# Start of a hybrid attention block: small loads moved, first token block cut in three, last weight slot by token, gate columns ahead of the query convolution

**Trace summary.** The page is one execution under the profiler, slowest core; times in us unless marked ns, Lnnn a source line. Parts: engine busy times, 40 slices in busy tenths (PEclk is TensorE's granted clock), DMA queues, the critical chain, the costliest instruction groups (busy, mean ns, idle before and its releaser), DMA issues.

```text
span 430.6 us, 5119 instructions; the slowest of 8 cores (418.9 to 430.6 us)
## 1 busy us (share of the span) xinstructions
PE 409.0 (95%) x2019; PEld 333.9 (78%) x2019; DVE 275.2 (64%) x311; ACT 221.2 (51%) x257; POOL 99.1 (23%) x68
## 2 busy tenths in 40 slices
PE   6899979999999999699997999999999899999996
PEld 5688858888888888488886789998555688888895
DVE  2361333634898225975059688636675999999991
ACT  3366551610122433120488687426635898887760
POOL 4051041020202202487229434444000000000000
PEclk9999989999999999899999999999999999999999
DMA  7999650031111117211047554484867999999941
GB/s 182 246 296 335 207 190 13 2 97 49 50 49 49 50 49 245 77 70 50 0 146 234 206 191 158 165 321 147 290 242 249 312 319 345 342 322 312 354 185 49
DMA packets 22144, 77.45 MB, mean 180 GB/s; under 512 B 2756, under 2 KB 3156, under 8 KB 22120
## 3 DMA queue, kind: packets, MB, share of 16 engines
q1 hardware_dynamic: 21816, 76.77, 54.0%
q0 software_dynamic: 304, 0.35, 0.5%
HBM read 76.52 MB, written 0.52 MB: 179 GB/s over the span
## 4 chain that ended last, share of the span: by engine, by line
PE 71%; DVE 13%; DMA 9%; SPq 3%; issue 2%; ACT 2%; DVEq 0%
PE PS L429 6%; PE PS L430 6%; PE PS L431 6%; DMA W_raw<-w_slots 6%; PE PS L820 5%; PE PS L822 4%; PE PS L821 4%; DMA xT<-x_by_dim 4%; PE PS L443 3%; PE PS L444 3%; PE PS L442 3%; PE PS L687 3%; PE PS L694 3%; PE PS L689 3%; PE PS L688 3%; DVE W_lo L410 2%
## 5 line engine op out<-in xcount | busy, mean ns | idle before, releaser
L893 ACT ACTIVATE W_hi<-W_raw 128x1024 fp32r<-128x1024 f32 x113 | 117.1, 1058 | 82.0 <-PE PS L431 21.8
L410 DVE TENSOR_TENSOR W_lo<-W_raw,W_hi 128x1024 fp32r<-128x1024 f32 x84 | 100.0, 1241 | 33.9 <-ACT W_hi L893 33.3
L410 POOL TENSOR_TENSOR W_lo<-W_raw,W_hi 128x1024 fp32r<-128x1024 f32 x29 | 72.9, 2521 | 124.4 <-ACT W_hi L893 124.4
L429 PE MATMUL PS<-W_hi,actT_hi 128*128 128x512 f32 x128 | 50.6, 396 | 3.9 <-DVE em_col L1341 3.9
L430 PE MATMUL PS<-W_lo,actT_hi 128*128 128x512 f32 x128 | 50.6, 395 | 0.0
L431 PE MATMUL PS<-W_hi,actT_lo 128*128 128x512 f32 x128 | 50.5, 394 | 0.0
L820 PE MATMUL PS<-W_hi,h_hi 128*128 128x512 f32 (+1 forms) x96 | 36.6, 381 | 1.4 <-DVE W_lo L410 1.4
L822 PE MATMUL PS<-W_hi,h_lo 128*128 128x512 f32 (+1 forms) x96 | 35.9, 374 | 0.0
L821 PE MATMUL PS<-W_lo,h_hi 128*128 128x512 f32 (+1 forms) x96 | 35.7, 372 | 0.0
L429 PEld LDWEIGHTS PS<-W_hi,actT_hi 128*128 128x128 f32 x128 | 24.4, 191 | 10.1 <-DVE q_aug L1337 4.3
L488 PE MATMUL PS<-W_hi,actT_hi 128*128 128x512 f32 x64 | 25.3, 396 | 4.0 <-DVE actT_lo L1160 4.0
(11 more groups left out here) (249 smaller groups left out, 777.6 us busy)
## 6 DMA issues: line engine op xcount, KB each, us to landing
W_raw<-w_slots SPq DMA_DIRECT2D x125, 512.0 KB, 6.6
X<-x SPq DMA_DIRECT2D x8, 512.0 KB, 13.7
xT<-x_by_dim SPq DMA_DIRECT2D x7, 512.0 KB, 10.3
W_raw<-w_slots SPq DMA_DIRECT2D x2, 256.0 KB, 4.8
g_ffn_bc<-g_ffn SPq DMA_DIRECT2D x1, 512.0 KB, 4.6
x_own<-x SPq DMA_DIRECT2D x1, 512.0 KB, 7.2
G_raw<-w_gates SPq DMA_DIRECT2D x1, 448.0 KB, 8.8
xT<-x_by_dim SPq DMA_DIRECT2D x1, 384.0 KB, 5.6
```

What stands on the lines that cost most here:

```text
L410: return engine.tensor_tensor(lo, raw(n), hi.bitcast(F32), ALU.subtract)
L429: pe.matmul(PS[:, t, :], actT_hi[:, k, tok], hi[:, cols], start=k == 0, stop=False)
L893: act.activation(parts(n)[0], raw(n), ACT.Copy).then_inc(hi_set, 1)
```

**Old kernel.**

- device time, median of 3: 430.03 us (430.03 to 431.54)
- profiled execution, its own time: 432.41 us
- its span on the slowest core (core 4): 430.6 us
- TensorE matmul busy: 409.0 us, 95%
- VectorE busy: 275.2 us, 64%
- ScalarE busy: 221.2 us, 51%
- GpSimd busy: 99.1 us, 23%
- DMA: 77.45 MB, mean 180 GB/s
- GpSimd's DMA queue (q0): 304 packets, 0.35 MB, 0.5% of 16 engines' span
- SyncE's DMA queue (q1): 21,816 packets, 76.77 MB, 54.0%

**Computes.**

```python
def hybrid_mixer(x, ...):                       # x is 1 x 1024 x 1024, f32
    proj = rms_norm(x, g_mix) @ w_in
    (qa, ka, va, fa, qb, kb, vb, ib, fb, ob, ga, gb) = split(proj)
    qa, ka = rms_norm(qa, g_q_fox), rms_norm(ka, g_k_fox)          # 8 heads of 64
    ya = fox_attention(qa, ka, va, log_sigmoid(fa + b_fox_f))      # causal, decay by the gate's cumulative sum
    qb, kb = split(silu(causal_conv4(concat([qb, kb]), conv_w) + conv_b))   # 4 heads of 128
    hb = mlstm_chunkwise(qb, kb, vb, ib + b_mlstm_i, log_sigmoid(fb + b_mlstm_f))
    yb = head_layer_norm(hb, g_mlstm_h) * sigmoid(ob)
    return (sigmoid(ga) * (ya @ w_fox_out) + sigmoid(gb) * (yb @ w_mlstm_out)) @ w_o

x = x + hybrid_mixer(x, ...)
x = x + (silu(h @ w_gate) * (h @ w_up)) @ w_down                   # h = rms_norm(x, g_ffn), d_ff 2816
```

**Modification.** Five things change. The five small constants (`taps`, `gate_bias`, `g_q_col`, `g_k_col`, `g_ml_bc`) are loaded by GpSimd after the root of the norms instead of at the start. `g_mix` is loaded from ScalarE's queue. The first x block comes in three pieces (256, 256 and 512 tokens) instead of two (256 and 768), and VectorE makes the hi part of the first piece. The last weight slot of the first pass is done token tile by token tile, and ScalarE splits the next three weight slots between the evacuations of tiles 3, 4 and 5 instead of ahead of all of them. VectorE copies the gate columns out of PSUM ahead of the 16 operations of the query convolution instead of behind them.

```diff
-EARLY = 2 * P
+X_CUTS = (0, 2 * P, 4 * P, SEQ)
+FIRST_CUTS = len(X_CUTS) - 1
 # TensorE, first pass (its first piece: three rounds of two matmuls, each behind its own wait)
+            pe.wait_ge(first_hi, 1)
+            pe.wait_ge(first_x, 1)
+            for t in early:
+                pe.matmul(PS[:, t, :], actT_hi[:, 0, t * P:(t + 1) * P], hi[:, 0:BLOCK], start=True, stop=False)
...
+            for s in range(3):
+                wait_split(pe, FIRST["va"] + s)
+                for i in range(1 if s == 0 else 0, 2):
+                    pe.wait_ge(act_lo, FIRST_CUTS + 2 * s + i)
+                    for t in range(TT):
+                        last = first_pass(s, i, t)
+                last.then_inc(slot_used, 1)
+            wait_split(pe, FIRST["va"] + 3)
+            pe.wait_ge(act_lo, FIRST_CUTS + KT - 1)
+            for t in range(TT):
                 for i in range(2):
...
+                    last = first_pass(3, i, t)
+                last.then_inc(pass_mm, 1)
 # ScalarE
+            act.dma_start(g_mix_col[:], g_mix).then_inc(gains_in, 16)
...
-            for n in range(4, 7):
-                split_hi(n)
...
                                scale=stat[:, 2, t:t + 1]).then_inc(evac, 1)
+                if 3 <= t < 6:
+                    split_hi(FIRST["kb"] + t - 3)
 # VectorE
+            dve.wait_ge(xT_part[0], 16)
+            dve.tensor_scalar(actT_hi[:, 0, early], xT[:, 0, early], g_mix_col[:, 0:1], None, ALU.mult).then_inc(first_x, 1)
...
             dve.tensor_tensor(qb_raw[:], PS[:, 1:1 + ML_HEADS, 0:PAST + P],
                               rstd_past[:].unsqueeze(1).to_broadcast([P, ML_HEADS, PAST + P]),
                               ALU.mult).then_inc(qb_step, 1)
-            for i in range(TAPS):
-                tap = TAPS - 1 - i
-                for j in range(ML_HEADS):
...
             dve.wait_ge(gate_turn, 1)
...
             dve.tensor_copy(negM_bc[:].rearrange("p h t -> p (h t)"), PS[:, 7, :]).then_inc(gate_out, 1)
+            for i in range(TAPS):
+                tap = TAPS - 1 - i
+                for j in range(ML_HEADS):
...
 # GpSimd
             pool.wait_ge(rooted, 1)
             pool.memset(kb[:, :, 0:PAST], 0.0).then_inc(kb_edge, 1)
             pool.wait_ge(cols_set, 2)
             for dst, src in ((taps[:], taps_in), (gate_bias[:], gate_bias_in), (g_q_col[0:FOX_DIM, :], g_q),
                              (g_k_col[:], g_k), (g_ml_bc[:], g_ml.partition_broadcast(P))):
                 pool.dma_start(dst, src).then_inc(consts_in, 16)      # stood ahead of lo(*unit("va"))
             lo(*unit("kb"))
 # SyncE
-            sp.dma_start(xT[:, 0, 0:EARLY], x_by_dim[:, 0, 0:EARLY]).then_inc(xT_first, 16)
-            sp.dma_start(g_mix_col[:], g_mix).then_inc(gains_in, 16)
-            sp.dma_start(xT[:, 0, EARLY:], x_by_dim[:, 0, EARLY:]).then_inc(xT_in[0], 16)
+            for c in range(FIRST_CUTS):
+                tok = slice(X_CUTS[c], X_CUTS[c + 1])
+                sp.dma_start(xT[:, 0, tok], x_by_dim[:, 0, tok]).then_inc(xT_part[c], 16)
```

More of the change, by code:

```diff
@@ L349, in hybrid_block @@
         xT_in = [sem(f"xT_in{k}") for k in range(KT)]
-        xT_first, w_first, first_hi, first_lo = sem("xT_first"), sem("w_first"), sem("first_hi"), sem("first_lo")
+        xT_part = [sem(f"xT_part{i}") for i in range(FIRST_CUTS)]
+        w_first, first_hi, first_lo, first_x = sem("w_first"), sem("first_hi"), sem("first_lo"), sem("first_x")
         gains_in, gates_in, real_in, consts_in = sem("gains_in"), sem("gates_in"), sem("real_in"), sem("consts_in")
@@ L474, in _ @@
             keep_warm(9)
-            for s in range(4):
-                n = FIRST["va"] + s
-                hi, lo = parts(n)
-                for i in range(2):
[L479 to L494, removed]
+            hi, lo = parts(FIRST["va"])
@@ new lines, in _ @@
+            early = range(X_CUTS[1] // P)
+            pe.wait_ge(first_hi, 1)
+            pe.wait_ge(first_x, 1)
+            for t in early:
+                pe.matmul(PS[:, t, :], actT_hi[:, 0, t * P:(t + 1) * P], hi[:, 0:BLOCK], start=True, stop=False)
+            pe.wait_ge(first_lo, 1)
+            for t in early:
+                pe.matmul(PS[:, t, :], actT_hi[:, 0, t * P:(t + 1) * P], lo[:, 0:BLOCK], start=False, stop=False)
+            pe.wait_ge(act_lo, 1)
+            for t in early:
+                pe.matmul(PS[:, t, :], actT_lo[:, 0, t * P:(t + 1) * P], hi[:, 0:BLOCK], start=False, stop=False)
@@ new lines, in first_pass @@
+            def first_pass(s, i, t):
+                hi, lo = parts(FIRST["va"] + s)
+                k = 2 * s + i
+                cols = slice(i * BLOCK, (i + 1) * BLOCK)
+                tok = slice(t * P, (t + 1) * P)
+                pe.matmul(PS[:, t, :], actT_hi[:, k, tok], hi[:, cols], start=k == 0, stop=False)
+                pe.matmul(PS[:, t, :], actT_hi[:, k, tok], lo[:, cols], start=False, stop=False)
+                return pe.matmul(PS[:, t, :], actT_lo[:, k, tok], hi[:, cols], start=False, stop=k == KT - 1)
@@ new lines, in _ @@
+            for c in range(1, FIRST_CUTS):
+                pe.wait_ge(act_lo, c + 1)
+                for t in range(X_CUTS[c] // P, X_CUTS[c + 1] // P):
+                    first_pass(0, 0, t)
+            for s in range(3):
[5 more added lines that the diff above has]
+                last.then_inc(slot_used, 1)
@@ L912, in _ @@
             act.wait_ge(gains_in, 16)
-            x_hi(0, slice(0, EARLY), xT_first)
-            x_hi(0, slice(EARLY, SEQ), xT_in[0])
+            for c in range(1, FIRST_CUTS):
+                x_hi(0, slice(X_CUTS[c], X_CUTS[c + 1]), xT_part[c])
             act.wait_ge(raw_in[RAW_AT[0]], 16)
@@ L1156, in x_lo @@
             def x_lo(k, tok):
-                part = k + 1 if k or tok.start else 0
-                dve.wait_ge(act_hi, part + 1)
                 dve.scalar_tensor_tensor(actT_lo[:, k, tok], xT[:, k % X_RING, tok], g_mix_col[:, k:k + 1],
                                          actT_hi[:, k, tok].bitcast(F32), ALU.mult, ALU.subtract).then_inc(act_lo, 1)
+            early = slice(0, X_CUTS[1])
+            dve.wait_ge(gains_in, 16)
+            dve.wait_ge(xT_part[0], 16)
+            dve.tensor_scalar(actT_hi[:, 0, early], xT[:, 0, early], g_mix_col[:, 0:1], None, ALU.mult).then_inc(first_x, 1)
             dve.wait_ge(first_hi, 1)
@@ L1165, in _ @@
                               ALU.subtract).then_inc(first_lo, 1)
-            dve.wait_ge(gains_in, 16)
-            x_lo(0, slice(0, EARLY))
-            x_lo(0, slice(EARLY, SEQ))
+            dve.wait_ge(first_x, 1)
+            x_lo(0, early)
+            for c in range(1, FIRST_CUTS):
+                dve.wait_ge(act_hi, c)
+                x_lo(0, slice(X_CUTS[c], X_CUTS[c + 1]))
             dve.wait_ge(hi_set, HI_COUNT[0])
@@ L1172, in _ @@
             for k in range(1, KT):
+                dve.wait_ge(act_hi, FIRST_CUTS - 1 + k)
                 x_lo(k, slice(0, SEQ))
@@ L1194, in _ @@
             lo(*unit("kb"))
-            dve.wait_ge(consts_in, 16 * 5)
-            dve.scalar_tensor_tensor(g_q_col[0:FOX_DIM, :], g_q_col[0:FOX_DIM, :], FOX_DIM ** -0.5, g_k_col[:],
-                                     ALU.mult, ALU.mult).then_inc(cols_set, 1)
             dve.wait_ge(rstd_mm, 1)
@@ L1215, in _ @@
             dve.wait_ge(z_set, 2)
+            dve.wait_ge(consts_in, 16 * 5)
             dve.wait_ge(z_lo_in, 16 * len(LO_ROWS))
@@ L1248, in _ @@
                                      ALU.mult, ALU.mult).then_inc(gate_v, 1)
+            dve.scalar_tensor_tensor(g_q_col[0:FOX_DIM, :], g_q_col[0:FOX_DIM, :], FOX_DIM ** -0.5, g_k_col[:],
+                                     ALU.mult, ALU.mult).then_inc(cols_set, 1)
             lo(*unit("ka", 0, 3))
@@ L1342, in _ @@
             dve.tensor_copy(negM_bc[:].rearrange("p h t -> p (h t)"), PS[:, 7, :]).then_inc(gate_out, 1)
+            for i in range(TAPS):
+                tap = TAPS - 1 - i
+                for j in range(ML_HEADS):
+                    dve.wait_ge(qb_step, max(1, 1 + ML_HEADS * (i - 1) + j + 1))
+                    src = qb_raw[:, j, tap:tap + P]
+                    if i == 0:
+                        dve.tensor_scalar(qb_acc[:, j, :], src, taps[:, j, tap:tap + 1], taps[:, j, TAPS:TAPS + 1],
+                                          ALU.mult, ALU.add).then_inc(qb_step, 1)
+                    else:
+                        dve.scalar_tensor_tensor(qb_acc[:, j, :], src, taps[:, j, tap:tap + 1], qb_acc[:, j, :], ALU.mult,
+                                                 ALU.add).then_inc(qb_step, 1)
             lo(*unit("vb", 2, 4))
@@ L1610, in _ @@
                                pattern=[[1, P]], channel_multiplier=-1).then_inc(const_set, 1)
[L1612 to L1615, removed]
             lo(*unit("va"))
-            pool.wait_ge(act_lo, KT + 1)
+            pool.wait_ge(act_lo, FIRST_CUTS + KT - 1)
             own_tok = slice(OWN * P, SEQ)
@@ L1626, in _ @@
```

(6 more changed lines are left out.)

**Estimate beforehand.** TensorE was taken to bound the kernel nearly everywhere. Core 4 went from 430.6 us, less 5.2, 3 and 1.3, to 421.1, core 3 to 421.7; with the slowest core near 422, it predicted 422.5 us, range 419.5 to 427.

**Effect.** Run time went down by 1.3%.

The kernel took 425.27 us in the median of four runs (423.09 to 426.1), beside 430.78 us for the kernel before on the same chip: a ratio of 0.9872 (95% interval 0.9838 to 0.9905), 5.5 us less. The forecast was 422.5 us with a range of 419.5 to 427. A ratio was taken against runs of the kernel before beside it, and need not be the quotient of the two medians given.

What follows compares the result with a forecast made beforehand.

Steps and rivals of the forecast that it cites:

- The step on the gate columns: Pass `vb` waits for gate columns behind the query convolution; copying them first takes 5.2 us off on cores that wait.
- The step on the start: TensorE waits 4.0 us for x; constants leaving the DMA queue there save 1 to 2 us on every core, 1.3 summed.
- The step on the gate rows: Late evacuations of `va` and the clock after them cost over 4 us; evacuation by token saves 3 us, core 4 alone.
- The sum: Core 4 to 421.1 us, core 3 to 421.7, core 5 near 421; slowest core near 422 us.
- dense weight loads: In later stages, where weight loads run densely, about 1 us of the gain was expected to be lost.
- The way to end slower: Constants issued at 48 us among `kb` weights delay GpSimd's lo parts and gate bias; new 2 us wait, 432 us; slower: 0.04.

**Why the prediction came out as it did.**

**The main cause.** What made the kernel faster is that VectorE copies the gate columns out of PSUM before the query convolution. Before, the pass `vb` could not enter its sixth bank until the convolution and then the copies were done, and four of eight cores stood still for it. Their stage from the first gate transpose to the first transpose of `ka` took 50.9 to 51.3 us, and 45.4 us after. This reordering alone, in the kernel before, took the time from 431.15 to 427.07 us, 4.1 us; undone in the kernel after, it cost 3.0 us (425.27 to 428.31). So it carries three to four of the 5.5 us.

**The step on the gate columns was right, and its price nearly.** The prediction said that core 4 waits 3.9 us, pays more for the lowered clock, and gets back 5.2 us; the stage shows 5.8 us on that core. It took core 3 to wait likewise, and it did (3.6 us). It didn't say why some cores wait and others don't. The convolution's 12 later operations took 9.1 us on the four cores that waited and 5.4 us on the other four, since a VectorE operation was held while GpSimd computed: five went through in 0.99 us between two splits of GpSimd, one in the 2.53 us of a split. With GpSimd's splits held until the convolution was over, and VectorE's order as before, the operations took 3.24 us, every core's stage 45.3 or 45.4 us, and the time was 426.69 us, against 427.07 us with the reordering. The two are one wait seen from two sides. The Trainium skill, in "SBUF — State Buffer", section "SBUF: two separate sides", describes the port pair that VectorE and GpSimd share as an exclusive lock held for a whole instruction, with the loser fully blocked. The trace agrees: the longest of the 12 took 2.5 us, a split's length, and the median 0.34 us.

**The step on the start had the right size and the wrong reason.** It gave 1.3 us to the constants leaving the DMA engines while x is awaited. The start did get shorter by that much: the first pass ends 1.2 us earlier in the mean of the cores. But with the constants put back at the start the time was 425.34 us, beside 425.27 us with them moved, and the gate rows ended only 0.3 us later. What changed is when the first matmul of the first pass starts: at 6.26 us in the mean before, at 4.93 us after, and at 5.09 us with the constants back. (The two other profiled kernels with the old start show 6.1 and 6.3 us, the three others with the new one 4.9 to 5.4 us.) On core 4 before, it waited for ScalarE's hi part, which came behind the load of `g_mix`, and for the lo part made from it; after, it starts on a hi part that VectorE makes. Which of the remaining edits carries it (x in three pieces, the hi part on VectorE, a matmul that no longer waits for the lo part, `g_mix` on ScalarE's queue) wasn't tried one by one and stays open.

**The step on the gate rows was right on core 4, and what it is worth in the time isn't settled.** It took 3 us off, on core 4 alone, for evacuations of `va` that no longer come late. From the end of the first pass to the end of the gate rows' matmuls core 4 took 12.9 us before and 8.3 us after, 4.6 us less. It wasn't alone: cores 5 and 6 waited for `va` too (1.4 and 0.6 us), and in the mean the stretch went from 9.3 to 8.3 us. With the last weight slot and ScalarE's three splits as before, and all else changed, the stretch took 9.1 us in the mean and the kernel 424.86 us, against 425.27 us with them changed; the two ran on different chips, and by the ratios to the kernel before (0.9909 and 0.9872, with intervals that overlap) this part could as well be worth 1.6 us. A wait that doesn't always fall on the slowest core doesn't move the maximum by its own length.

**The sum missed by 2.8 us.** It ended at 422 us for the slowest core and said 422.5 us for the time. First, it mixed two scales: in every run of the kernel after, the time is 1.8 us above the slowest core's span (424.72 and 422.9; 423.09 and 421.3), so 422 us of span is 423.8 us of time. (It also started from the profiled 430.6 us, while the slowest core of before had 429.2 us in the mean of eight later runs; that error went the other way and hid part of the miss.) Second, it followed the cores that were slow in one profile. It put core 4 at 421.1 us, core 3 at 421.7 and core 5 near 421, and they ended at 420.3, 417.6 and 420.2 us; core 3 had its last gate row 5.1 us earlier (64.4 to 59.3 us), where the sum gave its start 1.3 us. That the time still fell inside the range is in part luck, as these errors ran both ways. The slowest after was core 6, at 422.9 us, which had been the fastest before, at 418.9 us.

Core 6 lost its time in two places. Behind attention it took 166.5 us to the end, where every core of before took 165.3 or 165.4 us; ScalarE waited 4.8 us there for weights, beside 0.4 us before, and TensorE 0.8 us for a lo part of the feed-forward product. That is the 1 us which the prediction set aside for dense weight loads. The other loss it had at nothing. Attention took 47.6 us on six cores and 50.7 and 50.9 us on two, and those two were the slowest, at 422.9 and 422.0 us. On core 6 the granted clock was 0.66 over 10 us there, behind 10 us in which TensorE was busy for 7.5. It happened before the change too, on cores 1 and 2 (49.3 us), but those were 9 us and more ahead of the slowest, and nobody paid for it. With 13 matmuls that nobody reads added in TensorE's gaps no core took more than 48.3 us in attention, and the kernel took 423.02 us; that the falls of the clock are the whole difference in time is likely, with an interval too wide to show it.

**The way to end slower didn't happen.** GpSimd issued the constants on core 4 from 42.3 to 45.3 us and then stood idle for 6.3 us until ScalarE gave it the next split, so they delayed none of its splits. The prediction had them at 48 us.

**What to carry to other kernels.**

When eight cores run the same program and the slowest counts, compare a stage's length core by core before pricing a wait: half of the cores here had it, by where another engine's work happened to fall. Put the copies that free a PSUM bank ahead of arithmetic that nobody waits for yet, above all where that arithmetic shares its time with GpSimd. And price a gain against what the next slowest core will be, with its own random losses, not against the core that is slowest in one profile.

**What the runs showed of the hardware.**

GpSimd can be the one that is held, too. On core 4 of the kernel after, the last 12 operations of the convolution ran without a gap from 167.55 on at 3.23 us, and the split that GpSimd had started at 168.52 took 5.66 us in place of 2.4 (4.6 to 6.1 us on six of the eight cores); then one VectorE product of 0.69 us took 2.66 us beside it:

```profile
167.55 3.23 DVE L1365 SCALAR_TENSOR_TENSOR qb_acc<-qb_raw,taps,qb_acc 128x128 f32<-128x128 f32 x12
170.71 1.21 DVE L412 TENSOR_TENSOR W_lo<-W_raw,W_hi 128x1024 fp32r<-128x1024 f32 x1
172.07 2.66 DVE L1373 TENSOR_TENSOR q_aug<-q_aug,q_stat 128x512 f32<-128x512 f32 x1
...
168.52 5.66 POOL L412 TENSOR_TENSOR W_lo<-W_raw,W_hi 128x1024 fp32r<-128x1024 f32 x1 [1.74 <-ACT W_hi L914]
```

The granted clock can fall, from 2.4 to 1.2 GHz, behind gaps that are short one by one. On core 6 of the kernel after, none of the gaps ahead of the fall at 227 us was longer than 1.7 us (0.7, 0.7 and 1.7 us within 11 us). Six cores had the same gaps and kept their clock in that stage, so the gaps alone don't decide which core falls; with the gaps filled none fell there. The 16 small products of one head, around the fall and one head earlier on the same core:

```profile
219.90 1.90 PE L639 MATMUL PS<-va,probT 128*128 128x64 f32 x16
...
228.09 3.51 PE L639 MATMUL PS<-va,probT 128*128 128x64 f32 x16
```
